# A Fourier-mixing transformer block on one core: five gate products moved to TensorE, a separate buffer for the even sums, gate sums one unit later

**Trace summary.** How to read it: one execution, slowest core, us unless ns; L and a number is a source line. 1 busy time by engine, 2 the same in 40 slices (tenths; PEclk the granted TensorE clock), 3 DMA queues, 4 the chain that set the end, 5 groups by cost and what they waited for, 6 DMA issues and landing times.

```text
span 1645.3 us, 18416 instructions
## 1 busy us (share of the span) xinstructions
PE 1578.6 (96%) x7017; PEld 1229.8 (75%) x7017; DVE 1271.1 (77%) x1185; ACT 549.1 (33%) x668; POOL 17.8 (1%) x32
## 2 busy tenths in 40 slices
PE   6899599899999999999999999999999999999997
PEld 4664233688888888888888888888888888888875
DVE  6757898868888888886868686777777777777878
ACT  5320012553333333333333333333333333333332
POOL 0000000100000000000000000000000000000000
PEclk9999799899999999999999999999999999999998
DMA  9998899824444444433333323333333333333352
GB/s 343 364 409 352 336 397 367 305 88 143 160 151 164 146 157 148 144 107 102 102 102 102 102 102 102 102 102 102 102 102 102 102 102 102 102 102 102 104 204 103
DMA packets 97035, 272.71 MB, mean 166 GB/s; under 512 B 4388, under 2 KB 5716, under 8 KB 85076
## 3 DMA queue, kind: packets, MB, share of 16 engines
q1 hardware_dynamic: 93664, 249.91, 42.5%
q0 software_dynamic: 3184, 22.14, 3.8%
q10 hardware_dynamic: 144, 0.07, 0.0%
HBM read 263.71 MB, written 8.39 MB: 165 GB/s over the span
## 4 chain that ended last, share of the span: by engine, by line
PE 84%; DVE 11%; DMA 3%; issue 2%; ACT 1%; SPq 0%; DVEq 0%; ACTq 0%
PE banks L1405 16%; PE banks L1406 16%; PE banks L1407 16%; PE banks L1751 11%; PE banks L1755 11%; PE banks L1753 11%; DVE acc_s L902 2%; DVE acc_a L902 1%; DVE acc_b L1110 1%; DMA raw<-in_w_ada 1%; PE banks L1538 1%; PE banks L1548 1%; DVE mixw L1003 1%; PE banks L1423 1%; DVE stp L1244 1%
## 5 line engine op out<-in xcount | busy, mean ns | idle before, releaser
L1244 DVE TENSOR_TENSOR stp<-raw,stp 128x1024 fp32r<-128x1024 f32 x330 | 402.1, 1222 | 155.9 <-ACT stp L769 153.3
L769 ACT ACTIVATE stp<-raw 128x1024 fp32r<-128x1024 f32 x330 | 343.1, 1054 | 521.5 <-PE banks L1407 231.3
L1405 PE MATMUL banks<-acts,stp 128*128 128x512 f32 x1024 | 400.2, 391 | 0.2 <-DVE acts L1181 0.2
L1406 PE MATMUL banks<-acts,stp 128*128 128x512 f32 x1024 | 398.7, 389 | 0.0
L1407 PE MATMUL banks<-acts,stp 128*128 128x512 f32 x1024 | 398.6, 389 | 0.0
L1751 PE MATMUL banks<-stp,hid 128*128 128x512 f32 x840 | 326.9, 389 | 0.2 <-DVE stp L1244 0.2
L1755 PE MATMUL banks<-stp,hid 128*128 128x512 f32 x840 | 326.8, 389 | 0.0
L1753 PE MATMUL banks<-stp,hid 128*128 128x512 f32 x840 | 326.8, 389 | 0.0
L1265 DVE TENSOR_TENSOR dacc<-dacc,banks 128x1024 f32<-128x1024 f32 x202 | 245.6, 1216 | 14.3 <-PE banks L1755 14.3
L1405 PEld LDWEIGHTS banks<-acts,stp 128*128 128x128 f32 x1024 | 192.4, 188 | 40.5 <-DVE acts L1181 0.6
L1407 PEld LDWEIGHTS banks<-acts,stp 128*128 128x128 f32 x1024 | 192.4, 188 | 40.1
(11 more groups left out here) (205 smaller groups left out, 1245.8 us busy)
## 6 DMA issues: line engine op xcount, KB each, us to landing
raw<-in_w_ffn_in SPq DMA_DIRECT2D x64, 1024.0 KB, 6.3
raw<-in_w_ffn_out SPq DMA_DIRECT2D x64, 1024.0 KB, 5.1
raw<-in_w_ada SPq DMA_DIRECT2D x56, 1024.0 KB, 8.8
spare<-in_w_ada SPq DMA_DIRECT2D x24, 1024.0 KB, 11.2
mixw<-in_w_mix SPq DMA_DIRECT2D x16, 1024.0 KB, 9.6
gate_w<-in_w_ada POOLq DMA_DIRECT2D x16, 1024.0 KB, 5.3
xres<-in_x SPq DMA_DIRECT2D x4, 1024.0 KB, 11.3
xmix_d<-xres POOLq DMA_DIRECT2D x4, 1024.0 KB, 7.3
```

What stands on the lines that cost most here:

```text
L769: nc.scalar.activation(stp[:, slot, 0, :, :], source.rearrange("p (a n) -> p a n", a=2), ACT.Copy).then_inc(w_hi, 1)
L1244: nc.vector.tensor_tensor(stp[:, slot, 1, :, :], source.rearrange("p (a n) -> p a n", a=2), stp[:, slot, 0, :, :].bitcast(F32), ALU.subtra ...
L1405: nc.tensor.matmul(bank, w_hi_ap, m_hi, start=first, stop=False)
L1406: nc.tensor.matmul(bank, w_hi_ap, m_lo, start=False, stop=False)
```

**Old kernel.**

| what | value |
|---|---|
| median of three runs | 1648.06 us |
| profiled execution, its own time | 1647.04 us |
| profiled execution, span | 1645.3 us |
| TensorE busy over the span | 1578.6 us (96%) |
| VectorE busy over the span | 1271.1 us (77%) |
| highest DMA rate in one of 40 slices | 409 GB/s |
| 110 to 150 us: TensorE, VectorE busy; granted clock; DMA | 38.32, 19.64 us; 1.00; 394 GB/s |
| 150 to 190 us: the same | 22.76, 39.02 us; 0.81; 347 GB/s |
| 190 to 230 us: the same | 40.00, 33.76 us; 0.94; 341 GB/s |
| 230 to 270 us: the same | 40.00, 38.84 us; 1.00; 408 GB/s |
| 270 to 300 us: the same | 22.61 us, 24.87 us (of 30); 0.84; 318 GB/s |

**Task.**

```python
silu_c = jax.nn.silu(c)
mod_x = (silu_c @ w_ada[i] + b_ada[i])[:, None, :]
sh1, sc1, ga1, sh2, sc2, ga2 = jnp.split(mod_x, N_ADA, axis=-1)
hx = _modulate(x, g_norm_mix[i], sh1, sc1)
ox = fourier_mix(hx, fno_w_out[j])      # fftn over tokens and channels of a group, real part, then @ w_out
x = x + ga1 * ox
x = x + ga2 * _sq_relu_mlp(_modulate(x, g_norm_ffn[i], sh2, sc2), w_ffn_in[i], w_ffn_out[i])
return _rmsnorm(x, g_final)
```

**Patch.** Products 11 to 15 of the gate go from VectorE to TensorE, into bank 6: one after the shift's transform, one inside unit 2, one inside unit 3, two inside unit 4. The order in which the gate's tiles are loaded and the number of vector products beside each unit change with it. ScalarE copies bank 6 to `gate_rows`, and `row_sums` adds one matmul with a single row of weights for each column block. The even sums of `combine` are copied to a buffer of their own, two deep, instead of into `gated`. The gate's sums, and the first `update_x`, go from unit 6 to unit 7.

```diff
-    others = [("ada", j, k) for j in (GATE1, SCALE2) for k in range(DT)]
+    gate_order = [0, 11, 1, 12, 2, 3, 13, 4, 5, 14, 6, 7, 15, 8, 9, 10]
+    others = [("ada", GATE1, k) for k in gate_order] + [("ada", SCALE2, k) for k in range(DT)]
-    between = [1, 3, 3, 3, 3, 3] + [3, 3, 2, 3, 3, 2, 3, 2] + [0, LATE]
+    between = [2, 2, 3, 3, 3, 3] + [3, 2, 3, 3, 2, 3, 3, 2] + [0, LATE]
-    GATE1_AT = 6
+    GATE1_AT = 7
-    UPDATED = [6, 9, 13]
+    UPDATED = [7, 9, 13]
-    pe_order += [("ada", SCALE2, k) for k in range(DT - LATE, DT)]
+    pe_order += [("ada", j, k) for j in (GATE1, SCALE2) for k in range(DT - LATE, DT)]
-    first_after = {n: position[runs[n - SUMS_LEAD][-1]] for n in SPARE_MIX}
+    first_after = {n: position[runs[n][-1]] for n in SPARE_MIX}
+        gate_rows = place("gate_rows", [P, COLS], F32, at_hid)
+        even_sums = place("even_sums", [P, 2, 2, COLS], F32, at_w)
...
             def even_copy(d):
                 act.wait_ge(block_done, d + 1)
-                if d >= 1:
-                    act.wait_ge(x_updated, d)
+                if d >= 2:
+                    act.wait_ge(y_read, d - 1)
                 b = 4 * (d % 2)
-                nc.scalar.activation(gated[:, 0:2, :], banks[:, b:b + 2, :], ACT.Copy).then_inc(even_out, 1)
+                nc.scalar.activation(even_sums[:, d % 2, :, :], banks[:, b:b + 2, :], ACT.Copy).then_inc(even_out, 1)
...
             row_copy(0)
+            act.wait_ge(gemv_pe, pe_order.index(("ada", GATE1, DT - 1)) + 1)
+            nc.scalar.activation(gate_rows[:, :], banks[:, 6, :], ACT.Copy).then_inc(gate_rows_out, 1)
             even_copy(0)
...
             up_high(0)
+            act.wait_ge(y_read, DB - 1)
             up_high(1)
...
                 dve.wait_ge(even_out, d + 1)
-                nc.vector.tensor_tensor(gated[:, 2:4, :], gated[:, 0:2, :], banks[:, b + 2:b + 4, :],
+                if d >= 1:
+                    dve.wait_ge(x_updated, d)
+                nc.vector.tensor_tensor(gated[:, 2:4, :], even_sums[:, d % 2, :, :], banks[:, b + 2:b + 4, :],
                                         ALU.add).then_inc(combined, 1)
-                dve.wait_ge(combined, d + 1)
-                nc.vector.tensor_tensor(gated[:, 0:2, :], gated[:, 0:2, :], banks[:, b + 2:b + 4, :],
+                nc.vector.tensor_tensor(gated[:, 0:2, :], even_sums[:, d % 2, :, :], banks[:, b + 2:b + 4, :],
                                         ALU.subtract).then_inc(y_read, 1)
...
-            def row_sums(acc, bank, blocks=range(DB)):
+            def row_sums(acc, bank, blocks=range(DB), rows_too=None):
                 for d in blocks:
+                    if rows_too is not None:
+                        nc.tensor.matmul(banks[:, bank + d - blocks[0], :], ones[32 * d:32 * d + 1, :],
+                                         rows_too[32 * d:32 * d + 1, :], start=True, stop=False)
                     mm = nc.tensor.matmul(banks[:, bank + d - blocks[0], :], ones[:, :], acc[:, COLS * d:COLS * (d + 1)],
-                                          start=True, stop=True)
+                                          start=rows_too is None, stop=True)
...
+            gate_tiles = list(range(DT - LATE, DT))
             pe.wait_ge(w_lo, 2)
             products(1, (0,))
             turn_rows(1, 7)
             products(1, (1,))
             transform_shift()
+            pe.wait_ge(f0_done, 1)
+            gemv_rows(GATE1, gate_tiles[0])
             pe.wait_ge(w_lo, 3)
-            products(2)
+            products(2, (0,))
             turn_rows(2, 7, FT)
+            gemv_rows(GATE1, gate_tiles[1])
+            products(2, (1,))
             pe.wait_ge(w_lo, 4)
-            products(3)
+            products(3, (0,))
+            gemv_rows(GATE1, gate_tiles[2])
+            products(3, (1,))
...
-                if n == GROUPS * 2:
-                    pe.wait_ge(gate_ready, 2)
-                elif n == GROUPS * 3:
+                if n == GROUPS * 3:
                     pe.wait_ge(y_read, 2)
...
                 if n == GATE1_AT:
                     pe.wait_ge(y_read, 1)
-                    pe.wait_ge(gemv_step, SCALE1_STEPS + SHIFT1_STEPS + DT)
-                    row_sums(acc_s, 1, range(3)).then_inc(gate_sum, 1)
+                    pe.wait_ge(gemv_step, SCALE1_STEPS + SHIFT1_STEPS + DT - LATE)
+                    row_sums(acc_s, 1, range(3), gate_rows).then_inc(gate_sum, 1)
...
                 if n == GROUPS:
-                    products(n, (0,))
+                    even_part(n, 0)
                     even_part(n, 1)
+                    for k in gate_tiles[3:]:
+                        gemv_rows(GATE1, k)
                     row_end(0)
                     odd_part(n, 1)
+                    pe.wait_ge(gate_rows_out, 1)
+                    odd_part(n, 0)
+                elif n == GROUPS * 2:
+                    products(n, (0,))
+                    pe.wait_ge(gate_ready, 2)
+                    mm = products(n, (1,))
```

More of the change, by code:

```diff
@@ L353, in fourier_ffn_block @@
         f_zero, pick_set = sem("f_zero"), sem("pick_set")
-        block_done = sem("block_done")
+        block_done, gate_rows_out = sem("block_done"), sem("gate_rows_out")
         pairs_set, row_sum, row_out, gate_sum = sem("pairs_set"), sem("row_sum"), sem("row_out"), sem("gate_sum")
@@ L1122, in run_gemvs @@
                 for w in runs[n][first:last]:
+                    if w in pe_order:
+                        continue
                     if w[0] == "shift2":
@@ L1133, in _ @@
                     mix_sums(n + SUMS_LEAD)
+                if n >= 1:
+                    run_gemvs(n)
                 if n == 1:
-                    run_gemvs(1, 0, 2)
                     shift_token()
-                    run_gemvs(1, 2)
-                elif n >= 2:
-                    run_gemvs(n)
                 if n in COMBINED:
@@ L1418, in gemv_rows @@
                 u = position[("ada", j, k)]
-                bank, first = {SCALE1: (4, SHARE - 1), SHIFT1: (5, 0), SCALE2: (1, DT - LATE)}[j]
-                silus = silu_late[:, k - DT + LATE, :] if j == SCALE2 else silu32[:, k, :]
+                bank, first = {SCALE1: (4, SHARE - 1), SHIFT1: (5, 0), GATE1: (6, DT - LATE), SCALE2: (1, DT - LATE)}[j]
+                silus = silu_late[:, k - DT + LATE, :] if j in (GATE1, SCALE2) else silu32[:, k, :]
                 pe.wait_ge(raw_full[slot_at_unit[u]], filled[u])
@@ L1424, in gemv_rows @@
                                           held(u)[:, COLS * a:COLS * (a + 1)], start=(k == first),
-                                          stop=False)
+                                          stop=(j == GATE1 and k == DT - 1))
                 mm.then_inc(gemv_pe, 1)
@@ L1656, in _ @@
                     pe.wait_ge(gate_ready, 1)
-                    row_sums(acc_s, 1, (3,)).then_inc(gate_sum, 1)
+                    row_sums(acc_s, 1, (3,), gate_rows).then_inc(gate_sum, 1)
                 if q < GROUPS - 1:
@@ L1690, in _ @@
             gemv_rows(SCALE2, DT - 1)
-            pe.wait_ge(gemv_step, SCALE1_STEPS + SHIFT1_STEPS + 2 * DT - LATE)
+            pe.wait_ge(gemv_step, SCALE1_STEPS + SHIFT1_STEPS + 2 * (DT - LATE))
             add_share(1, acc_a).then_inc(col_sum, 1)
@@ L1781, in _ @@
             pe.wait_ge(h_relu, 2 * CHUNKS)
-            pe.wait_ge(gemv_step, SCALE1_STEPS + SHIFT1_STEPS + 3 * DT - LATE)
+            pe.wait_ge(gemv_step, SCALE1_STEPS + SHIFT1_STEPS + 3 * DT - 2 * LATE)
             row_sums(acc_a, 0).then_inc(col_sum, 1)
```

**Outcome.** About level: a run takes 0.24% more time than it did.

The changed kernel takes 1651.61 us (median of 13 runs, 1650.64 to 1658.18) against 1647.64 us (13 runs) for the kernel before: a ratio of 1.0024, with a 95% interval of 1.0017 to 1.0032. It is slower, by about 4 us.

A forecast was written before the change was run, and what follows sets the result against it. VectorE was taken to bound the mix stage; 12 us at most leaves it, but the late tile, slow clock, sums and unit 7 put the gate at about 212 us, eating the gain (about 0 to +1 us): 1648 us, range 1642 to 1652.

The forecast's parts named there:

- the stop: TensorE, unit 4: reached at about 163 us, product 15 waits 8 us for its tile, which lands by 171 us.
- the slow clock after the stop: TensorE after its wait in unit 4: the clock falls as after the earlier idle time, costing 2.6 us.
- sums 5.2, unit 7 8.5: TensorE after unit 6: the gate's sums take 5.2 us and unit 7 8.5 us; gate ready at about 212 us.
- VectorE's work is the same: VectorE after `update_x`, ended near 216 us against 215.2 us before: unchanged work, so the gain is eaten, about 0 to +1 us.
- the other end: Tile 15 lands before TensorE needs it: gate near 202 us, kernel about 1639 us; faster by over 0.2% had chance 0.30.

**Why the prediction was right or wrong.**

The prediction was no change (1648 us, within 0.2%); the kernel became slower by 0.24% (1651.6 us). What was forecast as the mechanism happened; the sum behind it was 3 to 4 us short, in the two terms named below. Units are the 16 steps of the multiplication by `w_mix`, counted from 0. Two traces of the changed kernel are used: the profiled execution (1655.7 us) and a second, typical one (1651.1 us).

**The main cause: the tile of gate product 15 arrives late and stops TensorE for 7.6 us.** Five of the gate's products did leave VectorE, which is busy 11.2 us less. But the load of tile 15 stands in the queue behind the `w_mix` tile of unit 6, and that one waits for unit 2's buffer until 158.8 us. TensorE reaches the product in unit 4 at 163.8 us and can begin it only at 171.4 us, when the tile has landed. VectorE then waits 5.6 us for the end of the first column block, which stands behind that product, and longer for the gate than before. The proof is one edit: with tile 15 loaded ahead of that `w_mix` tile and nothing else changed, the stop is gone and the kernel takes 1641.5 us, 10.1 us less than the changed kernel and 0.9961 (0.9950 to 0.9972) of the kernel before. So the change is a gain with that load order, and the late tile turned it into a loss. The 10.1 us include the second fall of the clock told below, which was gone in that trace as well.

**Right: the stop.** The prediction put the load at about 158 us, the landing at 171 us and a stop of 8 us; the trace has 158.8 us, 171.4 us and 7.58 us. It put 2.6 us on the slow clock after the stop: the granted clock was 0.56 on the mean from 171 to 175 us (0.50 in the second trace), and from the product's start to the end of unit 4 TensorE took 8.4 us (9.05 us in the second trace) where 6.8 us were put for full clock, so that the slow clock cost 1.6 and 2.3 us. The end of unit 6 came within 0.6 us of the forecast (195.1 us and, in the second trace, 196.0 us, for 195.6 us). So it was the lower of the two levels, 1.2 GHz of 2.4, that came after the engine had stood for 7.6 us. The Trainium skill, "TensorE: Matmul & The Clock Gate", section "Why this matters for your kernels", says that an idle gap between bursts of matmuls brings the clock back to half; the traces agree, with 0.56 and 0.50 behind the gap.

**Wrong: "sums 5.2, unit 7 8.5".** These are the matmuls that add up the gate's products over the partitions, and the unit behind them. Both terms were taken at full clock and at the pace of full matmuls. In the typical trace the sums took 6.3 us and unit 7 10.3 us, in the profiled execution 9.1 and 12.5 us, so that the gate's use began at 215.4 and 219.5 us and not at 212 us. The matmuls with one row of weights, and those between them, follow each other after 1.05 us and not 0.86 us; in the typical trace that is the whole excess of the sums, at a granted clock of 1.00. And the clock fell a second time, while TensorE was busy without a break: in the typical trace to 0.50 within unit 7, from about 203 to 207 us (with tile 15 early unit 7 ran at 1.00 and took 8.7 us), in the profiled execution from about 199 to 212 us. With 128 rows in the same matmuls (which adds up all rows of `gate_rows`, so that the gate's values differ), and the stop kept, the clock stayed at full speed there, VectorE began to use the gate at 212.3 us, and the kernel took 1649.7 us, 1.0003 (0.9994 to 1.0013) of the kernel before in its series, or 0.13% above the 1647.64 us of the result's: no change, within 0.2%, is what comes out where the two terms hold.

**Right, to about 1 us: "VectorE's work is the same" from there.** Before, VectorE stood at 215.2 us when it had ended the fifth vector product for the second norm's scale, the first `update_x` done before it. In the typical trace after, it has done the same work at 220.05 us, 4.85 us later; the span is 4.0 us longer (1649.3 against 1645.3 us), so 0.9 us was won back later.

**Right, to 2.5 us: the other end.** The prediction named a time of about 1639 us, with the gate near 202 us, should tile 15 land before TensorE needs it. With the tile loaded earlier the gate came near 204 us and the kernel took 1641.5 us.

**Not shown as a cause: the sums one unit later.** With them back in unit 6 and the tile still late, the kernel took 1654.6 us, 1.0038 of the kernel before. In that trace the clock was at 0.50 through nearly all of the sums, so what the place is worth at full clock is not shown; by an estimate from the rows it is at most 3 us. As the traces read, VectorE hides part of what the later place costs: it fits the sums and differences for unit 9 and two scale products (7.2 us) in before it has to wait.

**What was still missing** with the tile early of the 12 us that five vector products take (6 us won, 7.1 us by the spans of the two traces): VectorE stands 4.83 us for the `w_mix` tile of unit 6, 2.78 us for the gate and some 2 us in four short waits for loads between 186 and 200 us, 9.7 us in all where it stood 5.5 us before. That is 4.2 us of the 5 us that the trace lacks; the rest is open. This was read from the trace; no run took these waits away.

**What to carry to other kernels.**

When work moves to another engine, follow its data as well: in a queue that issues in order, an operand is as late as the worst wait of any load ahead of it (here tile 15 left only after 160 us, behind a load that waited until 158.8 us), so a product that is moved to an engine that comes to it sooner must also be loaded sooner. Then cost the new work at the clock that the engine will have at that place, and look for what stands behind it: here the end of a column block stood behind one product, and VectorE paid for it again.

**What the runs showed of the hardware that was not expected.**

TensorE's clock fell to half while the engine was busy without a gap. In the profiled execution the engine ran full units from 175 to 195 us at a granted clock of 1.00, then the sums, with single-row matmuls between full ones; in them the clock fell (0.84, then 0.50 from 200 to 210 us), and it rose again within unit 7. It fell in all three traces that had both the stop for tile 15 and the single rows: inside the sums in two (for about 13 us each), and in the third, the typical one, just behind them (for about 3 us). It did not fall with 128 rows in the same places, and it did not fall with single rows where tile 15 came early and there was no stop. That is one trace for each of these, so whether the single rows are the cause, whether they need the stop before them, or whether chance decided, stays open.

Where float32 matmuls of 512 columns with a single row of weights alternated with full ones, both kinds took longer, not shorter, than in a row of full ones at the same clock: 1.05 us from start to start against 0.86 us. The Trainium skill, "TensorE: Matmul & The Clock Gate", section "Why this matters for your kernels", says that a single matmul with 32 rows takes the time of one with 128; no run here has 32 rows, and with one row, in alternation with full ones, the traces show 0.2 us more for each. No run has single-row matmuls alone.
